# Differential attention: batches taken in pairs, with five probability buffers instead of three

### Which function is being tuned?

```python
proj = einsum('bsd,de->bse', x, w_in)            # B=4, S=4096, D=1024
q, k, v, glu, gates = split(proj)                # 8 heads, 2 components of 64, v of 128
q, k = apply_rope(q), apply_rope(k)
for i in range(SEQ // 128):                      # blocks of 128 queries, keys up to the block
    s = einsum('bhcqd,bhckd->bhcqk', q_i, k[:kend]) * 64 ** -0.5
    p = softmax(where(chunk_mask, s, -inf))
    att_i = einsum('bhqk,bhkv->bhqv', p[:, :, 0] - lam * p[:, :, 1], v[:kend])
att = rms_norm(att) * (1 - lam_init)
u = silu(layer_norm(depthwise_conv31(glu_a * sigmoid(glu_b))));  conv = u @ w_pw2 + b_pw2
g_att, g_conv = split(sigmoid(gates + b_gate))
h = layer_norm(alpha * x + (g_att * att + g_conv * conv) @ w_out)
y = layer_norm(alpha * h + square(relu(h @ w_ff1)) @ w_ff2)
```

### What was edited?

TensorE's program goes through the slots two at a time: the scores of the two batches after the pair, the fillers of both slots, the values of both. `PT` becomes a ring of five. In VectorE's program `rope` of a slot now comes before `difference`. Two of the MLP's `hr` tiles move to another address to make room. The two score buffers are as they were.

```diff
+NP = 5
-    k.PT = r.several(3, "PT", [128, 2, 512], BF16)
+    k.PT = r.several(NP, "PT", [128, 2, 512], BF16)
...
+    k.hr = r.several(2, "hr", [128, 512], F32)
...
-    k.hr = r.several(4, "hr", [128, 512], F32)
+    k.hr += r.several(2, "hrb", [128, 512], F32)
...
     scores(slots[0].b)
     scores(slots[1].b)
-    for n, slot in enumerate(slots):
+    for n in range(0, len(slots), 2):
         if n + 2 < len(slots):
             scores(slots[n + 2].b)
-        for u, half in slot.pieces:
+            scores(slots[n + 3].b)
+        for u, half in slots[n].pieces + slots[n + 1].pieces:
             unit(u, half)
-        values(slot.b)
+        values(slots[n].b)
+        values(slots[n + 1].b)
     mix(0)
...
     def exponential(b):
         n = len(b.slots) * 128
         ac.wait_ge(s["s_score"], b.n + 1)
-        if b.n >= 3:
-            ac.wait_ge(s["s_pv"], b.n - 2)
-        ac.activation(out=k.PT[b.n % 3][:, :, 0:n], ...
+        if b.n >= NP:
+            ac.wait_ge(s["s_pv"], b.n - NP + 1)
+        ac.activation(out=k.PT[b.n % NP][:, :, 0:n], ...
...
         if b.last:
             mask(b)
+        for u in slot.done("proj"):
+            rope(u)
         if diff is not None:
             difference(diff)
             norm.append((n + 2, diff))
         diff = b if b.last else None
-        for u in slot.done("proj"):
-            rope(u)
```

More of the change, by code:

```diff
@@ L755, in values @@
     def values(b):
-        pt = k.PT[b.n % 3]
+        pt = k.PT[b.n % NP]
         if b.last:
@@ L948, in exponential @@
         ac.wait_ge(s["s_score"], b.n + 1)
-        if b.n >= 3:
-            ac.wait_ge(s["s_pv"], b.n - 2)
-        ac.activation(out=k.PT[b.n % 3][:, :, 0:n], in_=P8[:, 2 * b.buf:2 * b.buf + 2, 0:n], func=AF.Exp, bias=cst[:, 0:1],
+        if b.n >= NP:
+            ac.wait_ge(s["s_pv"], b.n - NP + 1)
+        ac.activation(out=k.PT[b.n % NP][:, :, 0:n], in_=P8[:, 2 * b.buf:2 * b.buf + 2, 0:n], func=AF.Exp, bias=cst[:, 0:1],
                       scale=0.125).then_inc(s["s_exp"], 1)
@@ L1181, in mask @@
         n = len(b.slots) * 128
-        pt = k.PT[b.n % 3][:, :, n - 256:n]
+        pt = k.PT[b.n % NP][:, :, n - 256:n]
         ve.wait_ge(s["s_exp"], b.n + 1)
```

### What did one profiled run look like?

How to read it: one execution, slowest core, us unless ns; L and a number is a source line. 1 busy time by engine, 2 the same in 40 slices (tenths; PEclk the granted TensorE clock), 3 DMA queues, 4 the chain that set the end, 5 groups by cost and what they waited for, 6 DMA issues and landing times.

```text
span 1950.7 us, 42619 instructions; the slowest of 8 cores (1933.1 to 1950.7 us)
## 1 busy us (share of the span) xinstructions
PE 1691.1 (87%) x15488; PEld 1027.9 (53%) x15488; DVE 925.4 (47%) x2445; ACT 876.1 (45%) x1047; POOL 446.3 (23%) x960
## 2 busy tenths in 40 slices
PE   3478954439999999999999999998959999999998
PEld 1255533215676766666666666665524444444443
DVE  1475322203555556465555646553354547175344
ACT  0021242431577766766667666666823123041120
POOL 3022221413334333343333433231000000000000
PEclk9789977779999999999999999999979999999999
DMA  9965444621426223441432412027144555655552
GB/s 149 187 159 160 136 124 122 101 65 28 55 40 87 41 43 66 61 77 32 77 56 37 77 18 32 18 35 157 21 132 151 173 172 163 183 198 145 168 183 83
DMA packets 161275, 195.74 MB, mean 100 GB/s; under 512 B 124080, under 2 KB 137904, under 8 KB 150192
## 3 DMA queue, kind: packets, MB, share of 16 engines
q1 hardware_dynamic: 137536, 130.39, 25.8%
q0 software_dynamic: 23536, 62.63, 16.9%
HBM read 189.54 MB, written 45.09 MB: 120 GB/s over the span
## 4 chain that ended last, share of the span: by engine, by line
PE 75%; DVE 8%; DMA 6%; issue 5%; ACT 3%; SPq 2%; POOL 1%; DVEq 0%; ACTq 0%; POOLq 0%
PE P L727 15%; PE P L770 12%; PE P L832 11%; PE P L863 10%; PE P L751 9%; PE P L731 6%; PE P L647 3%; PE P L695 2%; PE P L793 2%; PE P L664 2%; ACT cm L913 2%; PE P L852 1%; SPq L359 1%; DVE Wm L1072 1%; DMA xo_bf<-xoT 1%
## 5 line engine op out<-in xcount | busy, mean ns | idle before, releaser
L951 ACT ACTIVATE PT<-P,cst 128x1024 bf16<-128x1024 f32 (+1 forms) x576 | 599.1, 1066 | 151.2 <-PE P L751 145.9
L770 PE MATMUL P<-VX,PT 128*128 128x129 bf16 x4352 | 353.9, 222 | 23.5 <-DVE PT L1184 23.2
L770 PEld LDWEIGHTS P<-VX,PT 128*128 128x128 bf16 x4352 | 293.8, 99 | 91.0 <-issue 37.2
L751 PE MATMUL P<-KQ 64*128 64x128 bf16 x4352 | 229.9, 220 | 15.0 <-ACT PT L951 7.7
L1174 DVE CAST VX<-P 128x128 bf16<-128x128 f32 x256 | 74.5, 291 | 281.3 <-PE P L727 281.2
L727 PE MATMUL P<-wqkv,xo_bf 128*128 128x384 bf16 x1024 | 206.4, 329 | 0.0
L547 POOL TENSOR_TENSOR kq<-ra,rb 128x64 bf16<-128x64 f32 (+1 forms) x256 | 103.8, 405 | 426.7 <-DVE rb L1178 426.3
L1002 ACT ACTIVATE hr<-P,cst 128x512 f32<-128x512 f32 x128 | 86.4, 685 | 208.0 <-PE P L832 206.5
L751 PEld LDWEIGHTS P<-KQ 64*128 64x128 bf16 x4352 | 130.5, 95 | 80.4 <-issue 22.8
L727 PE MATMUL P<-wqkv,xn_bf 128*128 128x256 bf16 x1024 | 152.0, 276 | 0.0
L832 PE MATMUL P<-h1T,W 128*128 128x512 bf16 x608 | 134.1, 382 | 16.2 <-DMA h1T<-h1b 16.2
(11 more groups left out here) (117 smaller groups left out, 1958.6 us busy)
## 6 DMA issues: line engine op xcount, KB each, us to landing
W<-wfb SPq DMA_DIRECT2D x39, 1024.0 KB, 5.9
Wb<-wfb SPq DMA_DIRECT2D x25, 1024.0 KB, 6.1
wfb<-w_ff POOLq DMA_DIRECT2D x16, 1024.0 KB, 8.4
wd<-Wm SPq DMA_DIRECT2D x8, 1280.0 KB, 5.6
Wm<-wd SPq DMA_DIRECT2D x8, 1280.0 KB, 7.1
xo<-xown POOLq DMA_DIRECT2D x16, 512.0 KB, 4.6
y<-h POOLq DMA_DIRECT2D x16, 512.0 KB, 3.4
wqkv<-w_qkv POOLq DMA_DIRECT2D x8, 768.0 KB, 7.5
```

The source lines that it names most:

```text
L751: mm = pe.matmul(P8[:, 2 * b.buf + c, i * 128:(i + 1) * 128], KQ[64 * c:64 * c + 64, key_block(sl), :], KQ[64 * c:64 * c + 64, 3 * b.j + 1 ...
L770: mm = pe.matmul(P8[:, 4 + b.jj % 2, c * 129:(c + 1) * 129], pt[:, c, i * 128:(i + 1) * 128], k.VX[b.h % 2][:, sl, 0:129], start=(b.first ...
L951: ac.activation(out=k.PT[b.n % 3][:, :, 0:n], in_=P8[:, 2 * b.buf:2 * b.buf + 2, 0:n], func=AF.Exp, bias=cst[:, 0:1], scale=0.125).then_in ...
```

### What were the times without the change?

| | |
|---|---|
| median of 3 runs | 1955.31 us (1952.19 to 1961.27) |
| profiled execution, its time | 1951.69 us |
| its span on the slowest core | 1950.7 us (cores 1933.1 to 1950.7) |
| PE busy | 1691.1 us, 87% |
| DVE busy | 925.4 us, 47% |
| ACT busy | 876.1 us, 45% |
| exponentials (L951) | 599.1 us, x576, mean 1066 ns |
| share of the chain that ended last: PE | 75% |

### Did it help?

The edit cost 1.2% of the run time.

The changed kernel took 1979.53 us (median of 4 runs, 1973.08 to 1981.79) against 1955.17 us: 24 us slower, ratio 1.0115, 95% interval 1.0081 to 1.015. The profiled execution took 1981.08 us, its span 1980.0 us. In some executions the chip granted the cores of one die or of both a lower clock and the kernel took longer; the ratios leave these out, and so the experiments are told by their ratio to the kernel before on the same chip, and by that ratio times 1955.2 us.

A forecast was written before the change was run, and what follows sets the result against it. TensorE was taken to set the pace in attention heads 0 to 6. Steps -53, mask waits -14 and score waits +25 summed to -42 us, giving 1913 us, range 1886 to 1950, faster with chance 0.75.

The forecast's parts named there:

- the wait for the mask: The values' wait on TensorE, 18 us in 700, mostly goes as both slots' fillers stand before it: perhaps 14 us saved.
- The step between 64-row scores and 128-row matmuls: TensorE, heads 0 to 6: about 0.21 us a batch, paid once per pair; 53 us saved over 252 pairs.
- Scores that wait for exponentials: Two score banks: a pair's second score waits for the previous pair's second exponential, notably at gate units; 25 us lost.
- The way to slower: ScalarE, held by gate units and fed in bursts, stretches pairs 3.17 to 3.3 us: 33 us more, 1988 us; slower 0.14.

### Why was the prediction wrong?

I forecast 1913 us, and the change measured 1979.5 us. The main cause: taking the batches in pairs did save the forecast time on TensorE, but ScalarE and VectorE still worked in an order made for single batches, and TensorE now waited for them longer than it had saved. Counted from the starts of its matmuls in heads 1 to 6, a head without waits fell from 111.1 to 103.6 us, while the waits rose from 4.8 to 15.6 us. With ScalarE's tanh moved behind a pair's exponentials and VectorE's two masks of a pair put first, and TensorE's program left in pairs, the kernel took about 1914 us, 2.1% less than before the change.

The step that failed is the wait for the mask, forecast to shrink by 14 us; besides, the scores' waits were sized too low and a moved instruction of VectorE was left out. Over the six heads 45 us were saved (forecast: 53 over seven), while the values' waits, the mask's for the most part, rose by 22 us, the scores' by 37 (forecast: 25) and the filler's by 6; heads 0 and 7 added 5. Together that is the 24, within the rounding.

- **The step between 64-row scores and 128-row matmuls costs 0.21 us, and pairs pay it half as often: right.** 7.6 us a head over 36 pairs is 0.21 us. The Trainium skill, "TensorEngine Tiling (Array Packing)", section Tiling Modes, says that a change of tiling mode drains TensorE. The traces agree as far as they go: 0.09 us are lost ahead of the scores and 0.12 us behind them, for eight matmuls and for sixteen alike. That a drain is the reason they do not show.
- **The wait for the mask goes, -14 us, since both fillers stand before the values: wrong, and in its sign.** It rose from 18.3 to 38.2 us in 700. I had counted the time on TensorE and not looked at VectorE's own order: the second batch's mask stands there behind rope and difference of the pair before and a normalization that waits for GpSimd. With both masks put first the values' waits fell from 7.7 to 2.4 us a head and the kernel took about 1944 us.
- **Scores that wait for exponentials, +25 us: the mechanism was there, mis-sized.** These waits rose by 6.1 us a head, 37 us over the six heads counted. The kernel before already showed ScalarE idle for 100 us ahead of gate units; with single batches TensorE had other work meanwhile. In pairs both scores are done before the filler starts, so ScalarE waited for a tanh with exponentials ready behind it, in the case read from the trace, at 800 us, for the last 1.1 of 2.91 us. With the tanh moved behind them the kernel took about 1953 us. The Trainium skill, "Perfetto Trace Analysis", section Per-instruction lifecycle, says that ScalarE, VectorE and GpSimd run strictly first in, first out. The trace agrees: ScalarE sat idle for 1.1 us with its scores ready.
- **VectorE's rope, moved ahead of difference, was not priced at all: left out.** Difference then waits for a filler, and the normalization and the mask behind it come late. With single batches and everything else of the change the kernel took about 1969 us, 14 us more than before. With pairs and rope put back it took about 1964 us. So some 15 of the 24 us go with the moved rope, and pairing by itself, with its saving and its waits, came to plus 9 us; each figure is uncertain by 4 to 5 us. About 5 us of the 24, an estimate from three to five stretches a core that cost some 1.2 us each, are TensorE at its lower clock behind the mask's waits of 1.9 us. With rope put back, or with both masks put first, there were none in heads 1 to 6.
- **The way to slower, a pair stretched from 3.17 to 3.3 us by ScalarE: close in size, half right in cause.** A pair in heads 1 to 6 went from 3.22 to 3.31 us (a head over 36). But the scores' waits alone, 6.5 us a head, would have been paid by the saving of 7.6; it took the masks as well.

Not tried: the new places of the probability buffers and `hr` tiles by themselves. With single batches and these places a head without waits took 111.2 us, as before, so nothing points to them. Nor were the two reorderings run together with rope put back. Head 7, where the gates are the only filler, took 105.6 to 116.8 us in the median over the cores from kernel to kernel; why was not looked into.

### What carries over to other kernels?

When one engine's program is regrouped, the programs of the engines that feed it have to be regrouped with it: walk through each in its own order and ask what stands ahead of the instruction that the first one will wait for. An idle time that costs nothing before, like ScalarE's 100 us ahead of gate units, is a place to look at first when the order changes: here it hurt. Count the work without waits and the waits apart; here the total said "slower" while the part that was changed had become 7% shorter.

### What was not expected of the hardware?

In the changed kernel a wait of 1.91 us was followed by a lower clock. The windows of that stretch (busy us and instructions of PE, PEld, DVE, ACT, POOL, then the granted clock, the DMA share and GB/s):

```profile
754.00:756.00 2.00, 0.43 (x8) 0.25 (x5) 0.88 (x2) 1.00 (x1) 1.63 (x4) 1.00 1.26 262
756.00:758.00 2.00, 1.67 (x22) 1.12 (x23) 1.72 (x8) 0.76 (x1) 0.59 (x2) 0.73 0.01 0
758.00:760.00 2.00, 2.00 (x8) 0.93 (x7) 0.30 (x2) 1.36 (x2) 0.74 (x2) 0.50 0.00 0
760.00:762.00 2.00, 2.00 (x36) 1.76 (x35) 1.71 (x5) 0.24 (x1) 0.61 (x2) 0.92 0.03 8
```

At 758 to 760 us the granted clock is 0.50, the lower level of 1.2 GHz, though TensorE is busy again. Eight projection matmuls took 2.54 us there, from start to the values' start:

```profile
756.33 0.39 PE L772 MATMUL P<-VX,PT 128*128 128x129 bf16 x4 [1.91 <-DVE PT L1188]
756.66 0.85 PE L753 MATMUL P<-KQ 64*128 64x128 bf16 x16
757.44 2.74 PE L729 MATMUL P<-wqkv,xo_bf 128*128 128x384 bf16 x8
759.98 1.27 PE L772 MATMUL P<-VX,PT 128*128 128x129 bf16 x16
```

One head later the same wait, 1.90 us before 876.10, was followed by a clock of 1.00, and the same eight took 1.31 us (876.99 to 878.30). So a wait of this length sometimes costs another 1.2 us behind it. The kernel before showed a clock of 1.00 in each window of 100 us from 600 to 1300. In the changed kernel the slowest core had four such stretches in heads 1 to 6, one in each of the windows of 40 us that start at 740, 960, 1080 and 1200 us, with a clock of 0.96; over 600 to 1300 us every core showed 0.99, in the kernel before 1.00. With both masks put first, or with rope put back, no wait of TensorE in heads 1 to 6 was longer than 1.6 us and there were no such stretches.
